# Moving loads and the memory norm forward, and one-hot rows interleaved by two tokens instead of four

**Profile.** One profiled execution on the slowest core, in us unless ns is written; L12 is line 12 of the kernel. 1 busy time (PEld: TensorE's weight loads), 2 busy tenths in 40 slices (PEclk: granted clock), 3 DMA queues, 4 the chain that ended last, 5 costly groups with the idle time before them and its releaser, 6 DMA issues.

```text
span 3460.2 us, 52870 instructions; the slowest of 8 cores (3443.6 to 3460.2 us)
## 1 busy us (share of the span) xinstructions
PE 3016.9 (87%) x15560; PEld 1496.8 (43%) x15560; DVE 2247.3 (65%) x6277; ACT 1358.3 (39%) x2294; POOL 129.8 (4%) x252
## 2 busy tenths in 40 slices
PE   5775987887766466999999999999999999999999
PEld 2332433443533244444565444466444456544444
DVE  3776555665389986777885577887477788433333
ACT  4664654554543354222343322244322244421112
POOL 0000000001000000000000000000000000000000
PEclk9887996777887766999999999999999999999999
DMA  7571634598466768887866654466654466665553
GB/s 123 85 116 20 83 44 104 123 141 143 96 128 127 139 157 259 201 206 198 233 222 215 217 177 154 164 221 213 241 183 162 155 203 223 218 234 195 194 184 128
DMA packets 171717, 573.23 MB, mean 166 GB/s; under 512 B 11824, under 2 KB 77360, under 8 KB 163120
## 3 DMA queue, kind: packets, MB, share of 16 engines
q1 hardware_dynamic: 149792, 377.75, 33.9%
q0 software_dynamic: 21648, 192.10, 27.6%
HBM read 579.45 MB, written 162.53 MB: 214 GB/s over the span
## 4 chain that ended last, share of the span: by engine, by line
PE 67%; DVE 15%; issue 7%; DMA 5%; ACT 5%; DVEq 1%; SPq 0%; ACTq 0%; POOL 0%; POOLq 0%
PE ps_pO L157 23%; PE ps_pA L157 22%; PE ps_pX L1499 6%; PE ps_pX L157 3%; PE ps_ppr L157 3%; PE ps_bpX L157 2%; PE ps_opr L157 2%; DMA sb_ut<-ub 1%; DVE sb_eq L1853 1%; PE ps_cpS L157 1%; DVE sb_eq L1850 1%; DVE sb_eq L1846 1%; PE ps_mpr L157 1%; PE ps_bpT L944 1%; PE ps_cpO L157 1%
## 5 line engine op out<-in xcount | busy, mean ns | idle before, releaser
L157 PE MATMUL ps_pO<-sb_vt,sb_gw 128*128 128x512 bf16 x4096 | 976.9, 382 | 31.8 <-DVE sb_acc L1918 16.8
L157 PE MATMUL ps_pA<-sb_hf,sb_ut 128*128 128x512 bf16 x4096 | 972.9, 381 | 7.7 <-DMA sb_ut<-ub 4.3
L1649 ACT ACTIVATE sb_ge<-ps_pA 128x512 bf16<-128x512 f32 x512 | 305.8, 597 | 1210.2 <-PE ps_pA L157 1143.1
L157 PEld LDWEIGHTS ps_pO<-sb_vt,sb_gw 128*128 128x128 bf16 x4096 | 404.0, 99 | 498.6 <-issue 46.8
L157 PEld LDWEIGHTS ps_pA<-sb_hf,sb_ut 128*128 128x128 bf16 x4096 | 404.8, 99 | 474.8 <-issue 18.4
L1918 DVE TENSOR_TENSOR sb_acc<-ps_pO,sb_acc 128x512 f32<-128x512 f32 x512 | 353.3, 690 | 331.3 <-PE ps_pO L157 313.8
L1942 DVE TENSOR_TENSOR sb_gw<-sb_ge,sb_wsl 128x512 bf16<-128x512 bf16 (+2 forms) x512 | 214.6, 419 | 339.7 <-ACT sb_ge L1649 304.7
L1640 ACT ACTIVATE sb_Wst<-ps_pX 128x512 bf16<-128x512 f32 x512 | 277.8, 596 | 206.7 <-PE ps_pX L1499 200.4
L1499 PE MATMUL ps_pX<-sb_rig,sb_ohj 128*128 128x128 bf16 x2048 | 282.5, 294 | 51.4 <-ACT sb_Wst L1640 31.4
L1499 PEld LDWEIGHTS ps_pX<-sb_rig,sb_ohj 128*128 128x128 bf16 x2048 | 226.0, 117 | 114.9 <-issue 66.4
L1882 DVE TENSOR_TENSOR sb_rig<-sb_iota,sb_sl 128x2048 bf16<-128x2048 bf16 x128 | 156.5, 1223 | 16.2 <-PE ps_pX L1499 14.6
(11 more groups left out here) (263 smaller groups left out, 3301.3 us busy)
## 6 DMA issues: line engine op xcount, KB each, us to landing
sb_ut<-ub SPq DMA_DIRECT2D x256, 512.0 KB, 4.6
sb_vt<-vb SPq DMA_DIRECT2D x64, 2048.0 KB, 9.8
wd_d<-sb_Wst POOLq DMA_DIRECT2D x32, 2048.0 KB, 8.5
sb_wsl<-wd_d SPq DMA_DIRECT2D x62, 1024.0 KB, 8.4
ub<-uT POOLq DMA_DIRECT2D x64, 512.0 KB, 9.2
vb<-ev POOLq DMA_DIRECT2D x64, 512.0 KB, 9.3
sb_xTp<-xTp POOLq DMA_DIRECT2D x6, 2048.0 KB, 15.2
sb_bxt<-xown SPq DMA_DIRECT2D x16, 512.0 KB, 8.7
```

Source lines behind the costliest of these rows:

```text
L157: m = pe.matmul(out_ap, lhsT=l, rhs=r, start=(i == 0), stop=(i == n - 1))
L1649: act.activation(out=ge[n % 2][:], in_=pA[n % 3][:], func=AF.Gelu_apprx_tanh).then_inc(S["ge"], 1)
```

**Starting point.**

| quantity | value |
|---|---|
| time, median of 3 | 3470.45 us (3464.82 to 3751.8) |
| profiled execution, its own time | 3462.14 us |
| its span, slowest core | 3460.2 us (cores 3443.6 to 3460.2) |
| granted TensorE clock, mean of a core | 0.914 to 0.921 |
| busy PE / DVE / ACT | 3016.9 / 2247.3 / 1358.3 us |
| one-hot matmuls (L1499) | 2048, busy 282.5 us |
| one-hot operations of VectorE (L1882, L1883, L1885) | 128 each, mean of one 1223, 1219, 1219 ns |
| VectorE's other two in a slot of the dense part (L1918, L1942) | 512 each, mean of one 690, 419 ns |
| eight dense matmuls (`pA` or `pO`) in the chain of waits, back to back | 1.73 us |
| first `abias` transfer in the chain of waits | 2.96 us |

**Reference program.**

```python
def _chunk_attention(q, k, v, rel_bias):
    ...
    s = jnp.einsum('bnqhd,bnkhd->bnhqk', q, k_band).astype(jnp.float32) * (ATT_HEAD_DIM ** -0.5)
    bias = rel_bias[:, rel_idx].astype(jnp.float32)
    s = jnp.where(valid[None, :, None, None, :], s + bias[None, None], NEG_INF)
    ...
def _memory_cross_attention(h, mem_n, w_q, w_kv, w_o):
    q = (h @ w_q).reshape(B, S, MEM_HEADS, MEM_HEAD_DIM)
    kv = (mem_n @ w_kv).reshape(B, M, 2, MEM_HEADS, MEM_HEAD_DIM)
    ...
def _peer(h, w_query, sub_keys, expert_u, expert_v):
    ...
    idx = jnp.take_along_axis(cand_idx, pos, axis=-1)
    g = jax.nn.softmax(top_s, axis=-1).astype(h.dtype)
    ...
        u = expert_u[it]
        act = jax.nn.gelu(jnp.einsum('td,tkd->tk', xt, u))
        return jnp.einsum('tk,tkd->td', gt * act, expert_v[it])
    ...
def reference(...):
    ...
        y_b = _chunk_attention(q, k, v, rel_bias[l])
        ...
        x = x + y @ w_out[l]
        x = x + _memory_cross_attention(_rmsnorm(x, norm_cross[l]), _rmsnorm(mem, norm_mem[l]),
                                        w_q_mem[l], w_kv_mem[l], w_o_mem[l])
        x = x + _peer(_rmsnorm(x, norm_ffn[l]), w_query[l], sub_keys[l], expert_u[l], expert_v[l])
    return _rmsnorm(x, norm_final)
```

**Modification.** The one-hot arrays are laid out in 8 groups of 2 tokens instead of 4 groups of 4, so the matmul of one token reads its operands with a step of 2 elements instead of 4. The attention bias is loaded by the end of stage o, into a range that the weights of three projections leave free, and the ranges of `w_kv`, `w_qT` and `w_o` move. The memory's norm (steps M0, M1, M2) runs at the end of stage b instead of the head of stage m. In the last stage the first three expert tiles are loaded ahead of the cross-attention loop, the second value tile after the first weight tiles, and `gfin` in the 40th dense slot. Table casts stop at step 100 instead of 112 before the dense part, and come at 2 of 5 slots instead of 1 of 3 in it.

```diff
@@ -90,7 +90,7 @@
     ident_d = dt_in("ident", [128, 128])
-    iota4_d = dt_in("iota4", [128, 512])
+    iota2_d = dt_in("iota2", [128, 256])
     iota16_d = dt_in("iota16", [128, 256])
@@ -568,6 +568,11 @@
 
+                def sp_o():
+                    sp.wait_ge(S["oT"], 16)
+                    for h in range(8):
+                        sp.dma_start(out=abias[:, h, :], in_=abias_d[:, h, :]).then_inc(S["ab_in"], 16)
+
                 def pe_o():
@@ -824,6 +829,7 @@
                 pool_o()
+                sp_o()
                 pe_o()
@@ -831,13 +837,13 @@
         BM = Arena(nc, base, [(76, TOP)])
+        w_qT = BM.take("w_qT", [128, 8, D], BF16)
+        abias = BM.take("abias", [128, 8, 640], F32)
         w_kv = BM.take("w_kv", [128, 8, 2048], BF16)
-        w_qT = BM.take("w_qT", [128, 8, D], BF16)
         w_o = BM.take("w_o", [128, 8, D], BF16)
...
         def stage_b():
-            abias = BM.take("abias", [128, 8, 640], F32)
             w_out = BM.take("w_out", [128, 8, D], BF16)
@@ -860,6 +866,12 @@
                         yield "S", i
+                    if i == NU - 3:
+                        yield "M0", 0
+                    if i == NU + 1:
+                        yield "M1", 0
+                    if i == NU + 2:
+                        yield "M2", 0
                     if 0 <= i - 3 < NU:
@@ -902,10 +914,6 @@
                 def sp_b():
-                    sp.dma_start(out=abias[:, 0, :], in_=abias_d[:, 0, :]).then_inc(S["ab_in"], 16)
-                    sp.wait_ge(S["ab_in"], 16)
-                    for h in range(1, 8):
-                        sp.dma_start(out=abias[:, h, :], in_=abias_d[:, h, :]).then_inc(S["ab_in"], 16)
                     for t in range(NTILE):
@@ -969,7 +977,13 @@
                             m.then_inc(S["bY"], 1)
+                        elif kind == "M1":
+                            pe.wait_ge(S["bx1"], 2 * NTILE - 2)
+                            pe.wait_ge(S["mch"], 1)
+                            mm_group(pX[:, 0:256], [(ones_d[:], msq[:, kc, :]) for kc in range(8)]).then_inc(S["mch"], 1)
                         elif kind == "X0" or kind == "X1":
+                            if g == NTILE - 1:
+                                pe.wait_ge(S["mch"], 3)
                             _, name, v = used["Y", g]
@@ -1001,6 +1015,11 @@
                             act.activation(out=PT[g % 2][:], in_=pT[used[kind, g][0] % 2][:, 0:5, :], func=AF.Copy).then_inc(S["bTa"], 1)
+                        elif kind == "M1":
+                            act.wait_ge(S["mch"], 2)
+                            act.activation(out=mrl[:], in_=pX[:, 0:256], func=AF.Ln, bias=cst[:, 0:1], scale=1.0).then_inc(S["mch"], 1)
+                            act.wait_ge(S["mch"], 3)
+                            act.activation(out=mrb[:], in_=mrl[:], func=AF.Exp, scale=-0.5).then_inc(S["mch"], 1)
                         elif kind == "Q":
@@ -1019,8 +1038,6 @@
                             if g == 0:
-                                dve.wait_ge(S["ab_in"], 16)
-                            elif g == 1:
                                 dve.wait_ge(S["ab_in"], 16 * 8)
@@ -1055,6 +1072,15 @@
                             dve.tensor_tensor(out=ybT[:], in0=pT[used[kind, g][0] % 2][:, 0:4, :], in1=gbB[:], op=ALU.mult).then_inc(S["bTd"], 1)
+                        elif kind == "M0":
+                            dve.wait_ge(S["mm_in"], 16)
+                            dve.wait_ge(S["bO"], 8 * 14)
+                            dve.tensor_tensor(out=msq[:], in0=memT[:], in1=memT[:], op=ALU.mult).then_inc(S["mch"], 1)
+                        elif kind == "M2":
+                            dve.wait_ge(S["mch"], 4)
+                            for kc in range(8):
+                                dve.scalar_tensor_tensor(out=mn[:, kc, :], in0=memT[:, kc, :], scalar=smalls[:, SM_MEM + kc:SM_MEM + kc + 1],
+                                                         in1=mrb[:], op0=ALU.mult, op1=ALU.mult).then_inc(S["mn"], 1)
                         elif kind == "X0" or kind == "X1":
@@ -1076,18 +1102,18 @@
         memT = MM.take("memT", [128, 8, 256], BF16)
+        mn = MM.take("mn", [128, 8, 256], BF16)
+        msq = MM.take("msq", [128, 8, 256], BF16)
+        mrl = MM.take("mrl", [128, 256], F32)
+        mrb = MM.take("mrb", [128, 256], F32)
         WS = Arena(nc, base, [(40, 72)])
         wS = WS.take("wS", [128, 8, 2048], BF16)
-        CW = Arena(nc, base, [(155, TOP)])
+        CW = Arena(nc, base, [(160, TOP)])
         wqry = CW.take("wqry", [128, 8, 16, 128], BF16)
...
         def stage_m():
-            mn = MM.take("mn", [128, 8, 256], BF16)
-            msq = MM.take("msq", [128, 8, 256], BF16)
-            mrl = MM.take("mrl", [128, 256], F32)
-            mrb = MM.take("mrb", [128, 256], F32)
             kvT = MM.take("kvT", [128, 16, 256], BF16)
@@ -1107,16 +1133,12 @@
                 def pe_m():
-                    pe.wait_ge(S["mch"], 1)
-                    mm_group(pr[7][:, 0:256], [(ones_d[:], msq[:, kc, :]) for kc in range(8)]).then_inc(S["mch"], 1)
                     pe.wait_ge(S["mn"], 8)
...
                         if u < 8:
-                            if u == 7:
-                                pe.wait_ge(S["mch"], 3)
                             for j in range(2):
@@ -1149,10 +1171,6 @@
                 def act_m():
-                    act.wait_ge(S["mch"], 2)
-                    act.activation(out=mrl[:], in_=pr[7][:, 0:256], func=AF.Ln, bias=cst[:, 0:1], scale=1.0).then_inc(S["mch"], 1)
-                    act.wait_ge(S["mch"], 3)
-                    act.activation(out=mrb[:], in_=mrl[:], func=AF.Exp, scale=-0.5).then_inc(S["mch"], 1)
                     for u in range(40):
@@ -1163,12 +1181,6 @@
                 def dve_m():
-                    dve.wait_ge(S["mm_in"], 16)
-                    dve.tensor_tensor(out=msq[:], in0=memT[:], in1=memT[:], op=ALU.mult).then_inc(S["mch"], 1)
-                    dve.wait_ge(S["mch"], 4)
-                    for kc in range(8):
-                        dve.scalar_tensor_tensor(out=mn[:, kc, :], in0=memT[:, kc, :], scalar=smalls[:, SM_MEM + kc:SM_MEM + kc + 1],
-                                                 in1=mrb[:], op0=ALU.mult, op1=ALU.mult).then_inc(S["mn"], 1)
                     for u in range(40):
@@ -1205,10 +1217,10 @@
             Wst = HI.take_n("Wst", [128, 128, 64], BF16, 2)
-            ohj = HI.take_n("ohj", [128, 4, 128, 4], BF16, 2)
-            rig = HI.take_n("rig", [128, 4, 128, 4], BF16, 2)
+            ohj = HI.take_n("ohj", [128, 8, 128, 2], BF16, 2)
+            rig = HI.take_n("rig", [128, 8, 128, 2], BF16, 2)
             sl = HI.take("sl", [128, 3, 512], BF16)
-            iota4 = HI.take("iota4", [128, 128, 4], BF16)
+            iota2 = HI.take("iota2", [128, 128, 2], BF16)
             iota16 = HI.take("iota16", [128, 16, 16], BF16)
@@ -1375,6 +1387,8 @@
                         sp.dma_start(out=xt[t][:], in_=x1_d[t]).then_inc(S["cxb%d" % t], 16)
+                    for c in range(3):
+                        load_u(c)
                     for t in range(NTILE):
@@ -1386,19 +1400,18 @@
                             sp.dma_start(out=xt[n % NX][:], in_=x1_d[n]).then_inc(S["cxb%d" % (n % NX)], 16)
-                    for c in range(3):
-                        load_u(c)
                     sp.wait_ge(S["c3e"], NTILE)
...
                     load_v(0)
-                    load_v(1)
                     load_first_w(0, 6, (1, 2))
                     load_first_w(1, 7, (3, 4))
-                    sp.wait_ge(S["cxb0"], 32 * len(range(0, NTILE, NX)))
-                    sp.dma_start(out=gfin[:], in_=gfin_d[:, :]).then_inc(S["gfin_in"], 16)
+                    load_v(1)
                     for n in range(N):
+                        if n == 40:
+                            sp.wait_ge(S["cxb0"], 32 * len(range(0, NTILE, NX)))
+                            sp.dma_start(out=gfin[:], in_=gfin_d[:, :]).then_inc(S["gfin_in"], 16)
                         if n % 2 == 0 and 3 + n // 2 < N // 2:
@@ -1424,7 +1437,7 @@
                     pool.dma_start(out=iota16[:], in_=iota16_d.rearrange("p (a b) -> p a b", a=16)).then_inc(S["io_in"], 16)
-                    pool.dma_start(out=iota4[:], in_=iota4_d.rearrange("p (a b) -> p a b", a=128)).then_inc(S["io_in"], 16)
+                    pool.dma_start(out=iota2[:], in_=iota2_d.rearrange("p (a b) -> p a b", a=128)).then_inc(S["io_in"], 16)
                     for s in range(NS):
@@ -1437,14 +1450,14 @@
                                 pool.dma_start(out=acc[:, t, :], in_=x2_d[t]).then_inc(S["yx%d" % t], 16)
-                        if s % 5 in (0, 2) and s < 112:
+                        if s % 5 in (0, 2) and s < 100:
                             if 8 <= s < 84:
...
                         g, r = divmod(n, NS)
-                        if g == 0 and r % 3 == 0 and r >= 9 and n_cast < N_CAST:
```

(9 more changed lines are left out.)

**After the run.** Faster: a run takes 2.7% less time than it did.

The changed kernel takes 3375.99 us (median), beside 3467.45 us for the kernel before on the same chips: a ratio of 0.9731, 95% interval 0.9715 to 0.9747, or 0.0269 x 3467 = 93 us less. In some runs the cores of one die had a lower clock and the time was several per cent longer; every ratio here leaves those runs out.

The account below looks back on a forecast made before the run. TensorE was taken as the dense part's limit, hardest among the one-hot matmuls, with VectorE letting only part of the saving through. 58 + 7 + 5 + 16 = 86 us off 3470 gave 3384 us, range 3350 to 3440.

Parts of the forecast that it names:

- TensorE's saving: One-hot stretch of the dense part: matmuls follow at 0.06 us instead of 0.115, so sixteen save 0.9 us a slot.
- VectorE's floor: Dense slots with one-hot matmuls: VectorE's five operations, about 4.6 us overlapped, hold a slot at about 4.7 us; 58 us saved.
- The loads ahead of the dense part: Ahead of the dense part: earlier loads remove the first expert tile's 15.81 us, counted as 12 us; fewer casts give 4.
- The bias and the memory norm: Head of the attention stage: bias transfers leave the chain, 7 us go; the moved memory norm gives about 5 us.
- The way to the other side: One-hot operations: VectorE loses its pace with runs of two, 1.22 to about 2.2 us each, about 3760 us; slower 0.09.
- the 28 counted for the moves: Outside the one-hot slots: 7 us for the bias, 5 for the memory norm, 16 for earlier loads and fewer casts.

**Why the prediction was right, and which of its steps were off.**

The forecast was 3384 us, range 3350 to 3440, and faster by over 2%; 3375.99 us was measured. **Main cause.** The matmuls of the one-hot arrays read their moving operand with a step of two elements instead of four. With that layout alone the kernel took 84 of the 93 us less (ratio 0.9759); with everything but the layout it took 13 us less (0.9962). With the step of two in the stationary array only, a one-hot matmul stayed at 294 ns and the span at 3455.1 us, so the gain needs the shorter step in the moving operand. Whether the stationary one's has to fall with it was not run.

**TensorE's saving: right.** The forecast read 294 against 229 ns for contiguous 128-column matmuls and estimated that matmuls in a set would follow each other by 0.06 us instead of 0.115. A set of eight went from 1.10 to 0.62 us: (0.62 - 0.237) / 7 = 0.055 us.

**VectorE's floor: wrong.** The forecast added VectorE's five operations up to 4.77 us, took them for about 4.6 us overlapped, put a floor of 4.7 us under the slot, and so counted 0.6 us for each of 96 slots, 58 us. A clean slot took 4.36 us, (181 - 150.1) / 32 = 0.97 us less than before. The durations in a trace overlap by more than the forecast allowed: `rig` starts at 1784.60 and `ohj` 1.13 us later, though `rig` lasts 1.22 us, and the whole round of five fits between 1784.60 and 1788.94, 4.34 us. TensorE's own work of the slot is 4.38 us by then, so VectorE held back none of its saving. The floor should have been read from the distances between starts. That term was sized at 58 us and is 93 us in a stretch with no other wait (3 x 30.9); the trace kept 83 of them.

**The loss in the first dense group: missed.** Two things took part of that back. The first is the faster casts, 2 slots of 5 instead of 1 of 3: the first 85 slots took 343.7 us instead of 329.9, and with the old casts in the changed kernel 328.0, with a ratio of 0.9687 to the kernel before instead of 0.9731. On the mean of the eight cores these are 339.5, 333.8 and 330.1 us, so the slowest core's 16 us overstate what the casts cost, some 9 us. The faster schedule issues 30 casts in these slots instead of 26; that they delay the expert tiles as transfers beside them is likely and was not shown by itself. The second thing came in the first group's one-hot stretch, with both the old and the new casts. There an expert tile landed 27 to 36 us after its issue. TensorE stood idle for it 2.9 to 10.1 us and for an eviction into `Wst` 2.8 to 3.9 us, and in the changed kernel it worked at a lower granted clock just after (0.73 and 0.83). The stretch took 159.5 to 168.6 us on the slowest cores, where the next two took 150.1. With slots of 5.33 us no core had such a stall under either cast schedule. The next two groups, which carry no casts, had none on any core; which of the transfers (expert tiles, casts, the stores of `Wst`) delays the others was not separated.

**The loads ahead of the dense part: wrong.** The forecast took a piece of 15.81 us in the chain of waits for time lost on the first expert tile, and counted 12 us for loading it earlier and 4 for fewer casts. The piece is the way of a transfer from its issue to its landing, and TensorE worked under most of it: before, it stood idle 1.49 us for that tile and 2.45 us for a GeLU shortly ahead of it, so about 4 us were to be had on that core. The tile is also not one of those that the change loads earlier: it is the fourth. Three buffers hold the first three, and the fourth can only be issued when the second slot is done. After, the piece is still there with 14.33 us, and TensorE stood idle 2.62 us; on the mean of the eight cores these waits fell from 6.5 to 3.5 us. Of the counted 16 us, 4.6 showed between the first one-hot operation and the dense part.

**The bias and the memory norm: right in size.** The stretch to the first output projection of stage b began 3.4 us later in this execution and ended 2.3 us earlier, so 5.7 us went where 7 were forecast: the mask's load now waits longer to land, 11.1 us of idle TensorE instead of 7.9. The memory products began 0.5 us after the end of the last `x1` store instead of 8.1, 7.7 us less, forecast 5.

**The way to the other side.** The forecast named VectorE losing its pace, at about 2.2 us an operation and 3760 us in all. In pairs it kept its 1.23 us. With both arrays laid out token by token an operation took 2.28 us, and the span was 3753.4 us. The Trainium skill, "VectorE: DVE Perf Modes", section "What auto-detection actually checks", lets 16-bit operands with a step of one run two elements at a time; the runs agree: in pairs the token's index is still read with an innermost step of one (1230 ns for 2048 elements), token by token it is read with a step of zero, and the operation takes 2282 ns.

So the sum came out close, 86 us forecast and 93 measured, in part by luck: a term that was 35 us too small met losses and smaller gains that it did not have. In the two traces, which are 84.4 us apart, these are 10 us of the 28 counted for the moves, 14 in the first 85 slots, 9 in the first one-hot stretch and 3 elsewhere, 36 together.

**What to carry to other kernels.**

When two engines use one interleaved array, measure both at every width: here, of 1, 2, 4 and 8, pairs are the one width at which VectorE stays at its shorter time (1.23 us an operation; single tokens 2.28) and TensorE at its shortest (0.62 us a set; fours 1.10, eights 2.02). Read an engine's floor from the distance between the starts of its operations, not from the sum of their durations. Read what a transfer costs from the idle time of the engine that waits for it, not from its piece in the chain of waits: pieces of 14 and 16 us stood for 2.6 and 1.5 us of idle TensorE here. And when a compute bound stretch gets shorter, look at once at the transfers under it: the same bytes now have less time, and a faster cast schedule made the first group 9 us longer on the mean of the cores.

**What the runs showed of the hardware that I had not expected.**

The cost of the step in the one-hot matmul's operands, from sets of eight matmuls of 128 columns in bf16 at a granted clock of 1.0 (2.4 GHz), both operands at the same step:

| step, elements | bytes | a set, us | mean of one, ns | from one to the next, us |
|---|---|---|---|---|
| 1 | 2 | 0.61 | 252 | 0.051 |
| 2 | 4 | 0.62 | 237 | 0.055 |
| 4 | 8 | 1.10 | 294 | 0.115 |
| 8 | 16 | 2.02 | 410 | 0.230 |

The times at step four are those of the kernel before, at two of the changed kernel. The last column is (set - mean) / 7; the mean of one at step one also holds matmuls at the lower clock, since TensorE often idled there (granted clock 0.85 from 1800 to 1816 us). From two on, the time from one to the next doubles with the step. That this is the moving operand's doing is shown at four, where the stationary one at a step of two left the mean at 294 ns; at eight the two were not taken apart. I had expected a step of four to be slow from the 294 ns; that it goes on to 410 ns at eight without levelling off I had only as one of two possibilities. The Trainium skill, "SBUF — State Buffer", section "Door 1: The DMA port swizzle", says that accesses run at full bandwidth as long as at least two fall into the same 16-byte line. By that a step of four bf16 elements (two to a line) would be free; for TensorE's moving operand the runs differ, and the measurement decides: with four to a line (a step of two) it ran at full pace, with two to a line at half of it.
